# Block 1's experts with the ring and the split depth of block 0

## The diff under test

In block 1 the ring has 12 places for 6, the split tiles are 4 pairs for 6, and the split runs 2 chunks ahead for 4. The semaphores of gathers and scatter-adds are no longer among those which the next stage clears and gives back, and GpSimd has a drain behind the last scatter-add, ahead of its wait for it, in both blocks.

```diff
--- before.py
+++ after.py
@@ -837,7 +837,7 @@
 
 
     nc = core.nc
-    PLACES, LEAD = (4, 2) if context else (6, 4)
+    PLACES, LEAD = 4, 2
     LAST = EXPERTS - 1
     QUARTER = D // GROUPS
     TURNS = 3 if context else 2
@@ -860,13 +860,16 @@
             xg_ctx, silu_ctx, hidden_ctx, y_ctx = (sb(n, [P, QUARTER]) for n in ("xg_ctx", "silu_ctx", "hidden_ctx", "y_ctx"))
             x_ctx_t, h_ctx_t = (sb(n, [P, 2, GROUPS, SLOTS_CTX]) for n in ("x_ctx_t", "h_ctx_t"))
             sum_ctx = psum("sum_ctx", 1)
-        (hi_done, lo_done, used, used_ctx, gathered, x_turned, x_hi_done, x_ready, silu_done, h_made, h_turned, h_hi_done, h_ready, y_ready,
-         scattered) = (core.sem(f"{name}_{n}") for n in (
-             "hi_done", "lo_done", "used", "used_ctx", "gathered", "x_turned", "x_hi_done", "x_ready", "silu_done", "h_made", "h_turned",
-             "h_hi_done", "h_ready", "y_ready", "scattered"))
-        gathered_ctx, silu_ctx_done, h_ctx_made, y_ctx_ready, scattered_ctx = (
-            core.sem(f"{name}_{n}") if context else None for n in (
-                "gathered_ctx", "silu_ctx_done", "h_ctx_made", "y_ctx_ready", "scattered_ctx"))
+        (hi_done, lo_done, used, used_ctx, x_turned, x_hi_done, x_ready, silu_done, h_made, h_turned, h_hi_done, h_ready,
+         y_ready) = (core.sem(f"{name}_{n}") for n in (
+             "hi_done", "lo_done", "used", "used_ctx", "x_turned", "x_hi_done", "x_ready", "silu_done", "h_made", "h_turned",
+             "h_hi_done", "h_ready", "y_ready"))
+        silu_ctx_done, h_ctx_made, y_ctx_ready = (
+            core.sem(f"{name}_{n}") if context else None for n in ("silu_ctx_done", "h_ctx_made", "y_ctx_ready"))
+
+        gathered, scattered = (core.stack.enter_context(nc.semaphore(f"{name}_{n}")) for n in ("gathered", "scattered"))
+        gathered_ctx, scattered_ctx = (core.stack.enter_context(nc.semaphore(f"{name}_{n}")) if context else None
+                                       for n in ("gathered_ctx", "scattered_ctx"))
 
         def is_round(e, n):
             return isinstance(e, int) and e == n
@@ -949,6 +952,7 @@
                     if e + 3 < EXPERTS:
                         gather(e + 3)
                     scatter(e)
+                nc.gpsimd.drain()
                 pool.wait_ge(scattered, 16 * EXPERTS)
                 if context:
                     pool.wait_ge(scattered_ctx, 16 * EXPERTS)
@@ -1939,7 +1943,7 @@
                 broadcast_rows(core, "rows1b", [(gain[:], core.mod_col(1, 2, 0))])
                 out_stage(core, x, gain[:], [(x[:], core.x_lat.rearrange(tokens, p=P))])
                 rows = s0.enter_context(nc.sbuf_tensor("rows1b", [P, 2, D], F32))
-                ring = RowRing(core, s_rows, 1, 6)
+                ring = RowRing(core, s_rows, 1, 12)
                 broadcast_rows(core, "rows1c", [(rows[:, n, :], core.mod_col(1, 4 - n, 0)) for n in range(2)]
                                + [(gain[:], core.vec[:, V_FG:V_FG + KC])])
                 feed_forward_choice(core, 1, 1, x, rows, [core.x_fin.rearrange(tokens, p=P)], Strips(core, (1, 5)), 2,
```

## The computation

```python
def expert_choice_ffn(h, w_router, w_gate, w_up, w_down):
    b, n, d = h.shape
    cap = CAPACITY_FACTOR * n // N_EXPERTS
    aff = jax.nn.softmax((h @ w_router).astype(jnp.float32), axis=-1)
    gates, idx = lax.top_k(jnp.swapaxes(aff, 1, 2), cap)
    xs = jax.vmap(lambda hb, ib: hb[ib])(h, idx)
    a = jnp.einsum('becd,edf->becf', xs, w_gate)
    up = jnp.einsum('becd,edf->becf', xs, w_up)
    y = jnp.einsum('becf,efd->becd', jax.nn.silu(a) * up, w_down) * gates.astype(h.dtype)[..., None]
    return jax.vmap(lambda ib, yb: jnp.zeros((n, d), yb.dtype).at[ib.reshape(-1)].add(yb.reshape(-1, d)))(idx, y)
# the last step of the kernel, behind block 1:
    return rms_norm(x, final_gain)
```

## Where the time went without the edit

| what | before |
| --- | --- |
| median of 3 runs | 2210.84 us (2206.36, 2210.84, 2210.98) |
| the profiled execution's own time | 2205.71 us |
| its span | 2203.7 us |
| mean granted TensorE clock | 0.934 |
| TensorE, VectorE, ScalarE, GpSimd busy | 1923.6, 1524.4, 1219.3, 216.2 us |
| mean of one w_hi copy, one w_lo subtraction | 1.92 us, 2.29 us |
| block 1's first expert product, last expert product | 1608.95 us, about 2167.6 us |
| final norm's first load | 2178.59 us |
| TensorE's waits from 2100 us on | 2.9 us, one, for `moe_h_lo` |

### Profiler output for the unedited kernel

How to read it: one execution, slowest core, us unless ns; L and a number is a source line. 1 busy time by engine, 2 the same in 40 slices (tenths; PEclk the granted TensorE clock), 3 DMA queues, 4 the chain that set the end, 5 groups by cost and what they waited for, 6 DMA issues and landing times. The chain is left out here.

```text
span 2203.7 us, 29780 instructions
## 1 busy us (share of the span) xinstructions
PE 1923.6 (87%) x11444; PEld 1489.0 (68%) x11444; DVE 1524.4 (69%) x1362; ACT 1219.3 (55%) x1088; POOL 216.2 (10%) x130
## 2 busy tenths in 40 slices
PE   7877699999999999994699897298489999999992
PEld 4654477777777777763477776285268888888882
DVE  1357567767776677762468786525889999999993
ACT  4232455656555565543477767302177777777772
POOL 0000101111111111110001111000001111111100
PEclk9988799999999999997799999598789999999996
DMA  8428778888888888875511211302699999999985
GB/s 323 172 87 331 295 284 286 306 310 298 303 289 306 304 311 290 290 248 172 180 39 34 67 72 39 152 11 87 257 340 387 392 401 392 391 401 392 401 331 172
DMA packets 180917, 558.81 MB, mean 254 GB/s; under 512 B 12063, under 2 KB 35831, under 8 KB 180855
## 3 DMA queue, kind: packets, MB, share of 16 engines
q1 hardware_dynamic: 167415, 516.00, 61.5%
q0 software_dynamic: 13440, 41.95, 7.8%
HBM read 511.78 MB, written 46.14 MB: 253 GB/s over the span
## 5 line engine op out<-in xcount | busy, mean ns | idle before, releaser
L1151 DVE TENSOR_TENSOR moe_w_lo<-row_raw,moe_w_hi 128x2048 fp32r<-128x2048 f32 x192 | 438.9, 2290 | 147.3 <-ACT moe_w_hi L1082 147.3
L1151 DVE TENSOR_TENSOR moe_w_lo<-raw,moe_w_hi 128x2048 fp32r<-128x2048 f32 x192 | 435.9, 2288 | 104.1 <-ACT moe_w_hi L1082 103.9
L1082 ACT ACTIVATE moe_w_hi<-row_raw 128x2048 fp32r<-128x2048 f32 x192 | 367.9, 1916 | 153.9 <-PE moe_y_sum L1007 76.6
L1082 ACT ACTIVATE moe_w_hi<-raw 128x2048 fp32r<-128x2048 f32 x192 | 367.8, 1918 | 122.7 <-PE moe_gate_sum L1007 73.8
L1007 PE MATMUL moe_gate_sum<-moe_w_hi,moe_x_hi 128*128 128x512 f32 x512 | 203.9, 398 | 2.0 <-DVE moe_x_lo L1157 1.7
L1007 PE MATMUL moe_y_sum<-moe_w_hi,moe_h_hi 128*128 128x512 f32 x512 | 202.9, 396 | 2.9 <-DVE moe_h_lo L1162 2.9
L1007 PE MATMUL moe_up_sum<-moe_w_hi,moe_x_hi 128*128 128x512 f32 x512 | 200.9, 392 | 0.0
L1007 PE MATMUL moe_gate_sum<-moe_w_lo,moe_x_hi 128*128 128x512 f32 x512 | 200.7, 392 | 0.0
L1007 PE MATMUL moe_gate_sum<-moe_w_hi,moe_x_lo 128*128 128x512 f32 x512 | 200.6, 392 | 0.0
L1007 PE MATMUL moe_y_sum<-moe_w_hi,moe_h_lo 128*128 128x512 f32 x512 | 200.2, 391 | 0.0
L1007 PE MATMUL moe_y_sum<-moe_w_lo,moe_h_hi 128*128 128x512 f32 x512 | 199.9, 390 | 0.0
(11 more groups left out here) (265 smaller groups left out, 3239.8 us busy)
## 6 DMA issues: line engine op xcount, KB each, us to landing
raw<-in_moe_w_up SPq DMA_DIRECT2D x122, 1024.0 KB, 8.9
row_raw<-in_moe_w_down SPq DMA_DIRECT2D x96, 1024.0 KB, 9.1
row_raw<-in_moe_w_gate SPq DMA_DIRECT2D x90, 1024.0 KB, 8.8
raw<-in_mod_w SPq DMA_DIRECT2D x48, 1024.0 KB, 8.0
raw<-in_moe_w_gate SPq DMA_DIRECT2D x38, 1024.0 KB, 9.5
raw<-in_moe_w_down SPq DMA_DIRECT2D x32, 1024.0 KB, 8.9
raw<-in_lru_w_in SPq DMA_DIRECT2D x8, 1024.0 KB, 8.7
row_raw<-in_moe_w_up SPq DMA_DIRECT2D x6, 1024.0 KB, 15.0
```

The costliest lines, as they stand in the source:

```text
L1082: nc.scalar.activation(w_hi[place][:], ring.raw[(static(e, t) + LEAD) % ring.PLACES][:], ACT.Copy)\
L1151: nc.vector.tensor_tensor(w_lo[place][:], ring.raw[(static(e, t) + LEAD) % ring.PLACES][:], w_hi[place][:].bitcast(F32), ALU.subtract).the ...
```

## Timing with the edit

About level: a run takes 0.22% more time than it did.

The changed kernel takes 2211.64 us, the median of 20 runs (2206.94 to 2216.8), beside 2206.55 us for the kernel before, also in 20 runs (2204.35 to 2213.68). The ratio is 1.0022, with a 95% interval of 1.0013 to 1.0030: about 5 us slower, with 3 to 6.6 us inside the interval. The kernel before is thus some 4 us faster than its first three runs had it (their median was 2210.84 us).

The account below looks back on a forecast made before the run. The prediction took TensorE, busy throughout block 1's loop, as the bound. It added 3.1 + 3.0 = +6 us at the stage's ends, drain 0, to runs between 2206 and 2211 us: 2215.5 us, range 2208 to 2223.

Parts of the forecast that it names:

- The loop gains nothing, since TensorE is already full.: Block 1's expert loop: TensorE is busy all of 50 us at full clock until 2150 us, so nothing to win.
- A lead of two chunks just suffices.: Block 1's loop: splits two steps ahead cause no expected waits, fitting by under 1 us; called the weak point.
- The margin of under 1 us: Block 1's loop: about 7.7 us of TensorE work against 1.9 and 2.24 us plus a VectorE burst of about 2.8 us.
- The price of 50/234 us per matmul: Block 1's loop: 12 matmuls per chunk at this time each, giving about 7.7 us for three chunks.
- The first gather is slowed by four further loads, +3.4 us, less 0.3 us for a shorter queue on VectorE.: Block 1's start: gather takes 7.7 us, not 4.3; VectorE has one split queued, not three; 3.1 us in the sum.
- The last split gets in front of the last hidden values, +3.0 us.: Block 1's last round: split of 1.9 + 2.29 us, about 1.2 us waiting anyway, lengthens TensorE's idle time by about 3.0 us.
- The drain runs beside the last scatter-add and is worth 0.: Stage exits: GpSimd's drain overlaps the last scatter-add and changes the time by 0.
- the forecast sum of +6 us: Whole kernel: 3.1 us at block 1's start plus 3.0 us in its last round, with the drain at 0.
- slower by over 0.2%: Whole kernel: the outcome given chance 0.60, beside 0.34 for within 0.2% and 0.06 for faster by over 0.2%.

## Afterwards

### Why the prediction was right, but for one term

The main cause of the slowdown, about 5 us (ratio 1.0022, interval 1.0013 to 1.0030), is two waits of TensorE at the ends of block 1's experts. The first product comes 3.3 us later, because four further loads run ahead of the first gather, and TensorE stands still 3.1 us longer in the last round, because the last chunk is split in front of the last hidden values. Every wait of TensorE there goes straight into the time. By the traces GpSimd's drain gave 3.8 us back at the exits of the two blocks.

- *The loop gains nothing, since TensorE is already full.* Right. TensorE was busy 50 of 50 us before and after, and first product to last turned hidden values took 541.9 us before, 542.3 us after.
- *A lead of two chunks just suffices.* Right that it suffices. No wait for a low part of a chunk appears in block 1's loop. With ring, lead and drain in place and only the two ends repaired the kernel took 0.9988 (0.9977 to 0.9999) of the time before; the kernel before with only the drain and the new semaphores took 0.9985. The margin of under 1 us was sized too small: near the end of the changed kernel's loop ScalarE's copies, each released by TensorE, start 2.72 us apart, so three chunks keep TensorE busy for 8.2 us and not 7.7. The price of 50/234 us per matmul had counted the short transposes among the matmuls.
- *The first gather is slowed by four further loads, +3.4 us, less 0.3 us for a shorter queue on VectorE.* Right in mechanism and size. The gather landed after 7.8 us in place of 4.3 us, and the first product came 13.7 us behind the index list in place of 10.4 us. With those loads held back until the gather had landed it was 4.5 us and 10.3 us. The gather of block 0, which had run under such loads all along with 7.7 us, was the right row to take the price from.
- *The last split gets in front of the last hidden values, +3.0 us.* Right. TensorE's idle time went from 2.9 to 6.0 us, and with that split moved behind the hidden values it was 3.3 us. The prediction left out a smaller term: after the longer idle time TensorE worked longer at the lower clock (products 0.43 us apart and not 0.23, from the first one on for 4.4 us, where before it was from the fourth on for 3.3 us), so the last stretch took 15.2 us, not 14.5.
- *The drain runs beside the last scatter-add and is worth 0.* Wrong; this is the step that failed. It was priced as a cost that hides, with no row read for what it might save. From the last scatter-add to the next stage's first load took 11.8 us at block 0's exit and 9.25 us at block 1's; with the drain it was 9.5 and 7.8 us, so -3.8 us in all. Taking only the drain out of the changed kernel brought back 11.7 and 9.4 us. With the drain and the new semaphores alone, the kernel before took 0.9985 (0.9973 to 0.9996) of its time.

So the forecast sum of +6 us was that of the ring and the lead alone. With the drain taken out of the changed kernel, the stretches that the change touches (the two ends and the loop of block 1's experts and both blocks' exits) took 6.9 us more than before, and the timed ratio was 1.0025 (1.0016 to 1.0034). In the changed kernel the same stretches took 3.6 us more, and its runs about 5 us, with 3 to 6.6 us in the interval. The forecast of 2215.5 us lies 3.9 us above the measured 2211.64 us. Some 3 us of that is its base: it was built on early runs of the kernel before between 2206 and 2211 us, and 20 runs have their median at 2206.55 us. The remaining 0.9 us is a balance: the drain's gain, put at nothing, pulled one way, and the longer slow clock (0.6 us), which was left out, the other. That the sum comes so near the measured 5 us is therefore in part luck. The forecast that it is slower by over 0.2%, held for the likeliest at 0.60, is met by the ratio of 1.0022, but the interval from 1.0013 reaches below that bound.

What stays open is how much of the drain's gain the changed kernel keeps in time. On the kernel before the timed runs show a gain (0.9985). In the changed kernel the traces say 3.8 us at both exits with and without the drain (11.7 + 9.4 against 9.5 + 7.8 us), but the timed ratios, 1.0025 without it and 1.0022 with it, have overlapping intervals. Sorting the runs by their mean granted clock settles it only in part. Among those at 0.933 and above the changed kernel has a median of 2209.19 us (9 runs), without the drain 2212.55 us (6 runs), and the kernel before 2205.78 us (14 of its 29 runs): the drain is worth 3.4 us there and the whole change costs 3.4 us, close to the traces. Among those at 0.931 and below it is 2214.63 us (11 runs) with the drain and 2214.36 us (4 runs) without, so no gain shows. This sorting was made afterwards and on few runs.

Why the drain shortens an exit is shown only from outside. The last scatter-add's landing took 6.1 us in the kernel before and 6.3 us in the changed one at block 0's exit, so the time behind the landing fell from 5.7 to 3.2 us. One reading is that GpSimd must come to rest before a stage ends, and that with the drain ahead of its wait it does so while the transfer is still under way; this is argued and not shown, as no row shows that work itself. The Trainium skill, "Perfetto Trace Analysis", section "DMA Instruction — SWDGE (GPSIMD)", says that a GpSimd DMA's row ends when the descriptors are written and not when the data has moved. The trace agrees: the row lasts 1.55 us, the landing comes after 6.1 us.

### What to carry to other kernels

A deeper ring or a shorter lead that still suffices, for a loop whose TensorE is already full, acted here only at the stage's ends: look there for the first small transfer that shares the queues with new bulk loads, and for the last preparation that stands in front of something more urgent. A wait for that small transfer ahead of the bulk loads, and one split moved back, returned 3.3 and 2.7 us here by the traces. A GpSimd drain in front of the wait for the last indirect DMA was worth 1.2 to 2.6 us at each stage exit, also by the traces.

### What the runs showed of the hardware

A gather of 128 rows of 4 KB took 4.3 to 4.5 us where no load was under way when it was issued, and 7.8 us with four loads of 1 MB issued just ahead of it. Leaving GpSimd's explicit drain out of the changed kernel cost 2.2 us at block 0's exit and 1.6 us at block 1's, while the last scatter-adds landed after 5.9 to 6.3 us with and without it. After an idle time of 2.9 us TensorE's first two products still ran at the higher clock (granted clock 1.00 from 2154.8 to 2155.4 us), and the lower level of 1.2 GHz set in during the third and stayed for 3.3 us behind it (0.50 from 2155.8 to 2158.6 us). After one of 6.0 us the first product was slow already (0.50 from 2164.7 us on), and the lower level lasted 4.4 us.
